# Other places for the norm steps of two feed-forward stages in a transformer layer

**Trace summary.** How to read it: one execution, slowest core, us unless ns; L and a number is a source line. 1 busy time by engine, 2 the same in 40 slices (tenths; PEclk the granted TensorE clock), 3 DMA queues, 4 the chain that set the end, 5 groups by cost and what they waited for, 6 DMA issues and landing times.

```text
span 1882.3 us, 28154 instructions; the slowest of 8 cores (1874.8 to 1882.3 us)
## 1 busy us (share of the span) xinstructions
PE 1750.0 (93%) x8708; PEld 811.0 (43%) x8708; DVE 1089.3 (58%) x1409; ACT 693.8 (37%) x1186; POOL 539.0 (29%) x563
## 2 busy tenths in 40 slices
PE   2779999999999989788899999999999999999999
PEld 1334545545453444332344444444333444444443
DVE  1445446444445677697888788788554544544444
ACT  2540111111124555475766666666544211111110
POOL 4220001000014376365555455455253100000000
PEclk9889999999999999998999999999999999999999
DMA  9914245051512211110535435435484213203013
GB/s 179 238 48 82 38 86 102 16 95 25 94 19 56 57 73 51 52 34 1 119 67 90 98 62 101 93 56 94 68 139 80 46 23 59 40 4 68 0 51 129
DMA packets 39905, 133.28 MB, mean 71 GB/s; under 512 B 4304, under 2 KB 4560, under 8 KB 39120
## 3 DMA queue, kind: packets, MB, share of 16 engines
q0 software_dynamic: 30400, 106.97, 31.6%
q1 hardware_dynamic: 9360, 24.51, 3.8%
HBM read 211.16 MB, written 15.73 MB: 121 GB/s over the span
## 4 chain that ended last, share of the span: by engine, by line
PE 81%; DVE 6%; issue 4%; ACT 3%; DMA 3%; POOL 2%; DVEq 0%; ACTq 0%; POOLq 0%
PE ps L628 17%; PE ps L600 16%; PE ps L595 16%; PE ps L1202 12%; PE ps L1288 5%; PE ps L1305 4%; PE ps L839 3%; DMA arena<-w_ffn_in 2%; DVE tmpf L1327 1%; DVE tmpf L1311 1%; PE ps L1325 1%; PE ps L933 1%; PE ps L1301 1%; PE ps L1302 1%; DVE tmpf L532 1%
## 5 line engine op out<-in xcount | busy, mean ns | idle before, releaser
L632 DVE SCALAR_TENSOR_TENSOR xT<-ps,cols,xT 128x512 f32<-128x512 f32 x384 | 285.4, 750 | 269.7 <-PE ps L628 261.3
L612 ACT ACTIVATE tmpf<-ps 128x512 f32<-128x512 f32 (+1 forms) x198 | 113.2, 572 | 739.2 <-PE ps L595 697.0
L1202 PE MATMUL ps<-arena,ring 128*128 128x512 bf16 x1024 | 286.8, 381 | 13.6 <-ACT tmpf L1226 5.5
L614 DVE TENSOR_TENSOR arena<-ps,tmpf 128x512 bf16<-128x512 f32 (+1 forms) x198 | 131.1, 662 | 253.4 <-PE ps L600 190.3
L628 PE MATMUL ps<-arena,ring 128*128 128x512 bf16 (+1 forms) x928 | 238.6, 372 | 11.0 <-DVE xT L632 5.6
L600 PE MATMUL ps<-arena,ring 128*128 128x512 bf16 (+1 forms) x1088 | 245.1, 368 | 0.0
L595 PE MATMUL ps<-arena,ring 128*128 128x512 bf16 (+1 forms) x976 | 218.6, 367 | 0.0
L628 PE MATMUL ps<-arena 128*128 128x512 bf16 (+1 forms) x656 | 173.7, 368 | 0.7 <-DVE xT L632 0.7
L1351 ACT ACTIVATE tbf<-ps 128x512 bf16<-128x512 f32 x256 | 147.0, 599 | 63.4 <-PE ps L1288 44.1
L1202 PEld LDWEIGHTS ps<-arena,ring 128*128 128x128 bf16 x1024 | 99.1, 98 | 144.7 <-issue 32.8
L600 PEld LDWEIGHTS ps<-arena,ring 128*128 128x128 bf16 x1088 | 106.9, 98 | 116.1 <-issue 2.8
(11 more groups left out here) (155 smaller groups left out, 2244.4 us busy)
## 6 DMA issues: line engine op xcount, KB each, us to landing
ring<-w_in POOLq DMA_DIRECT2D x40, 512.0 KB, 6.6
ring<-w_ffn_in POOLq DMA_DIRECT2D x29, 512.0 KB, 8.1
ring<-w_ada POOLq DMA_DIRECT2D x27, 512.0 KB, 14.6
xT<-x POOLq DMA_DIRECT2D x8, 1024.0 KB, 52.6
ring<-w_ab POOLq DMA_DIRECT2D x16, 512.0 KB, 5.3
ring<-w_o POOLq DMA_DIRECT2D x16, 512.0 KB, 6.0
out<-xT SPq DMA_DIRECT2D x32, 256.0 KB, 2.5
arena<-w_ffn_in POOLq DMA_DIRECT2D x15, 512.0 KB, 8.3
```

The source lines that it names most:

```text
L612: P.op("act", lambda e: e.activation(out=tmpf[:, sg, 0:n], in_=ps[pg][:, 0:n], func=AF.Silu), reads=[ps_b[pg]], writes=[tmpf_b[sg]])
L614: P.op("dve", lambda e: e.tensor_tensor(out=act[pa][:, jj, 0:n], in0=ps[pu][:, 0:n], in1=tmpf[:, sg, 0:n], op=ALU.mult), reads=[ps_b[pu], ...
L632: P.op("dve", lambda e: e.scalar_tensor_tensor(out=b["xsl"](m), in0=ps[po][:, 0:n], scalar=cols[:, b["ig"], m:m + 1], in1=b["xsl"](m), op0 ...
L1202: ins = e.matmul(ps[bank][:, 0:512], w3[:, k, c0:c0 + 128], rhs(k), start=(k == 0), stop=(k == nk - 1))
```

**Starting point.**

| | before |
|---|---|
| time, median of 3 runs | 1901.16 us (1882.88 to 2072.66) |
| the profiled execution's own time | 1883.87 us |
| its span on the slowest core | 1882.3 us (all cores: 1874.8 to 1882.3) |
| TensorE busy | 1750.0 us, 93% of the span |
| VectorE busy | 1089.3 us, 58% |
| ScalarE busy | 693.8 us, 37% |
| GpSimd busy | 539.0 us, 29% |
| mean granted TensorE clock, core 5 | 0.984 |

**Computes.**

```python
def _rmsnorm(t, g):
    t32 = t.astype(jnp.float32)
    r = t32 * lax.rsqrt(jnp.mean(t32 * t32, axis=-1, keepdims=True) + EPS)
    return (r * g.astype(jnp.float32)).astype(t.dtype)
def _modulate(h, shift, scale):
    return h * (1.0 + scale) + shift
def _swiglu(h, w_in, w_out):
    gate, up = jnp.split(h @ w_in, 2, axis=-1)
    return (jax.nn.silu(gate) * up) @ w_out
...
        x = x + 0.5 * g1 * _swiglu(_modulate(_rmsnorm(x, norm_ffn1[i]), sh1, sc1),
                                   w_ffn1_in[i], w_ffn1_out[i])
        ctx = ctx + 0.5 * cg1 * _swiglu(_modulate(_rmsnorm(ctx, norm_ffn1[i]), csh1, csc1),
                                        w_ffn1_in[i], w_ffn1_out[i])
...
        h = _modulate(_rmsnorm(x, norm_mix[i]), sh2, sc2)
        hc = _modulate(_rmsnorm(ctx, norm_mix[i]), csh2, csc2)
...
        x = x + 0.5 * g3 * _swiglu(_modulate(_rmsnorm(x, norm_ffn2[i]), sh3, sc3),
                                   w_ffn2_in[i], w_ffn2_out[i])
```

**Modification.** It moves the letters of the placement texts. In the first FFN's first group, the norms of the second and the fifth block (`blocks` 1 and 4) take the form without `add`: squares in turn on ScalarE and VectorE, and eight ones-matmuls in place of two. The third block's first squares go into the last slot of the block two before it, its second ones-matmul from the sixth slot of the block before it to the third, its Ln from the sixth to the fourth, all its products from the eighth to the fifth. The fourth block's second ones-matmul and its last products come one slot earlier; the fifth block's Ln comes two slots earlier. In the last group, the mixer's norms `j0` and `j4` start one slot later, so that the Ln stands in the last slot, behind the block's last Silu, and their products start one slot later. In the second FFN the sums of squares for block 2 are on VectorE in place of GpSimd, and the first products stand one slot later.

```diff
         plan0 = {}
-        place(plan0, 0, ffn_job(blocks, 1, 0, add="dve"), "||q0123|q456|o0 q7|o1 l|p0123|p4567")
+        place(plan0, 0, ffn_job(blocks, 1, 0), "||q0123|o0 q4567|o1|l|p0123|p4567")
         fast = dict(pr=("dve", "pool", "dve", "dve", "pool", "dve", "dve", "dve"),
                     aff=("act", "act", "pool", "act", "act", "pool", "act", "act"))
-        place(plan0, 1, ffn_job(blocks, 2, 1, **fast), "q01|q23|o0|q4567||o1 l||p01234567")
-        place(plan0, 2, ffn_job(blocks, 3, 0), "q0123|o0 q4567||o1 l|p01|p23|p45|p67")
-        place(plan0, 3, ffn_job(blocks, 4, 1, add="dve"), "q0123|q456|o0 q7||o1 l|p01|p234|p567")
+        j = ffn_job(blocks, 2, 1, **fast)
+        place(plan0, 0, j, "|||||||q0123")
+        place(plan0, 1, j, "o0|q4567|o1|l|p01234567")
+        place(plan0, 2, ffn_job(blocks, 3, 0), "q0123|o0 q4567|o1|l|p01|p234|p567|")
+        place(plan0, 3, ffn_job(blocks, 4, 1), "q0123|o0 q4567|o1|l|p01|p23|p45|p67")
         place(plan0, 4, dict(x=lambda _: None), "")
         j0, j4, j1 = p1_job(0, 0), p1_job(4, 1), p1_job(1, 5, tts=(6, 7))
         plan_last = {}
-        place(plan_last, 2, j0, "q01|q23|q45|q6|o0 q7||o1 l")
+        place(plan_last, 2, j0, "|q01|q23|q45|q6|o0 q7||o1 l")
         plan_last[(3, 0)] = [lambda: inherit(hA_b, ffn1_blocks[0]["hb"])]
-        place(plan_last, 3, j0, "p0|p1|p2|p3|p4|p5|p6|p7")
-        place(plan_last, 3, j4, "q01|q23|q45|q6|o0 q7||o1 l")
+        place(plan_last, 3, j0, "|p01|p2|p3|p4|p5|p6|p7")
+        place(plan_last, 3, j4, "|q01|q23|q45|q6|o0 q7||o1 l")
         plan_last[(4, 0)] = [lambda: inherit(hB_b, ffn1_blocks[1]["hb"] + ffn1_blocks[2]["hb"])]
-        place(plan_last, 4, j4, "p01|p23|p45|p67")
+        place(plan_last, 4, j4, "|p01|p23|p45|p67")
         place(plan_last, 4, j1, "q01|q23|q45|q6|o0 q7||o1")
...
         plan2 = {}
         for bi in (2, 3):
-            j = ffn_job(ffn2_blocks, bi, bi % 2, add="pool")
+            j = ffn_job(ffn2_blocks, bi, bi % 2, add="dve" if bi == 2 else "pool")
             place(plan2, bi - 2, j, "|q01|q23|q45|q6|o0 q7||o1 l")
-            place(plan2, bi - 1, j, "p01|p2|p3|p4|p5|p6|p7")
+            place(plan2, bi - 1, j, "|p01|p23|p4|p5|p6|p7")
```

**After the run.** The edit saved 0.71% of the run time.

The changed kernel takes 1874.42 us (median of 20 runs, 1861.82 to 1998.91) against 1882.89 us for the kernel before (median of 20 runs). The ratio is 0.9929 with a 95% interval of 0.9901 to 0.9957: faster by about 13 us.

A forecast was written before the change was run, and what follows sets the result against it. TensorE was taken to bound the kernel, through waits and the lowered clock after them. Gains of 18.5 us less 2 to 2.5 us gave net 16 us off 1883.87 us: 1868 us, 8 chances in 10 for 1852 to 1889 us.

The forecast's parts named there:

- The fifth block of the first FFN: At 136.65, TensorE's 5.61 us wait for VectorE's residual update: Ln two half units earlier removes most of it, 6 us.
- The last group: At 593.04, TensorE's 4.41 us wait for a product after a queued Silu: the Ln moves behind that Silu, 6 us.
- The second FFN: Fifth stretch, 5.5 us lost: the chain keeps GpSimd's sums and the late products, so the gain is 2 us.
- The third and fourth block: First FFN: earlier Ln, but products ahead of a needed Silu, 1 us; ones-matmul and products half to one unit earlier, 3.5 us.
- The cost: Twelve more ones-matmuls, half of them 256 wide, a full one some 0.24 us: 2 to 2.5 us against the gain.
- The rival that didn't come: Third block's held-up Silu outweighs the earlier Ln, VectorE's fuller queue moves waits: 7 us lost, 1891 us; no own chance given.

**Why the prediction was right, and where its steps were not.**

The forecast was 1868 us, 16 us off the profiled execution's 1883.87 us, within 1852 to 1889 us. The time is 1874.42 us; the profiled execution takes 1866.26 us, 17.6 us less. The direction, the size and the range held. By places the prediction gave the first group 8 to 8.5 us net, the last group 6 and the second FFN 2; they gained 8.6, 6.1 and 4.9 us.

**The main cause.** In three places the steps of a norm's chain (squares, ones-matmul, Ln and Exp, products) stood in the in-order queues ahead of steps that TensorE needed soon: a Silu, its product, a residual update, and in the second FFN the next norm's squares too. The change puts the chain's steps where they hold up less. With the first group's new texts alone, that group fell from 99.4 to 90.7 us and the time from 1882.12 to 1873.96 us (1872.86 us in the traced execution, against 1866.26 with the whole change), with the other two places where they were; the last group adds 6.1 us and the second FFN 4.9 us. A good part of each gain is the clock: behind a long wait eight matmuls took 3.62 us, at half clock, in place of 1.89 us. Two windows of the kernel before show it, the first right behind the second FFN's wait of 3.37 us, the second a few us later (length, busy us of TensorE's matmuls and loads, VectorE, ScalarE and GpSimd, granted clock, DMA share, GB/s); the clock is 0.50, that is 1.2 GHz, and then 1.00, 2.4 GHz:

```profile
1453.40:1456.50 3.10, 3.10 (x8) 1.16 (x9) 0.27 (x1) 2.38 (x3) 0.56 (x1) 0.50 0.03 5
1460.00:1463.00 3.00, 3.00 (x16) 1.35 (x15) 1.09 (x2) 2.39 (x3) 0.77 (x1) 1.00 0.00 0
```

The Trainium skill, "PSUM — Partial Sum Buffer", section "Engine vs sequencer instructions", says that the queues of ScalarE, VectorE and GpSimd are strictly first in, first out. The traces agree: in the changed kernel the last two Silus of the second block ran only at 84.38 us, behind the third block's last affine steps (scale and shift, the end of a product), although their matmuls had started at 73.20 and 74.94 us.

**The fifth block of the first FFN: right size, wrong lever.** The prediction expected 6 us from the wait of 5.61 us for the residual update, because "its Ln now comes two half units earlier". The loss around it, length less busy time times clock, fell from 7.7 to 2.7 us. But the Ln's slot moved by one half unit, not two, and that move is none in ScalarE's queue, since no other step of ScalarE stands between the two slots. With the Ln and the products put back and the ones-matmul left early, TensorE waited 2.94 us, and from the fourth block's first matmul to the fifth's it took 32.2 us against 31.3 in the changed kernel. With the second ones-matmul put back too, the wait was 5.61 us again, as before, the stretch took 36.9 us and the kernel 1869.8 us. It is the ones-matmul's place in TensorE's own queue, two half units earlier, that lets the Ln start 3.5 us sooner (8.4 against 4.9 us ahead of the conditioning matmuls, line 372, that follow the fourth block's). That the squares are no longer summed on VectorE does nothing by itself: with the new form and the old places the old wait was back. It may still be what allows the early place, since the last of those sums began at 118.97 us in the kernel before and the place comes at 118.48 us there; that was not tried. So it was luck that the 6 us came about: the move that was named for them changes nothing in ScalarE's queue.

**The last group: right, but not by the Ln alone.** The prediction gave 6 us to "the Ln moves behind that Silu". The stretch from the last conditioning matmul (line 372) to the mixer's first fell by 6.06 us, from 51.52 to 45.46. With the Ln alone moved, the wait of 4.41 us became 0.69 us, yet the stretch fell by only 2.5 us, to 48.99: the first products now followed the Ln at once, and five more waits of 0.61 to 1.07 us came in. In all TensorE waited 4.7 us there, 4.85 us before; what was gained is the clock, with 1.89 us in place of 3.62 us for the eight matmuls soon after the wait. With the squares and ones-matmuls a slot later as well the stretch took 47.70 us, with the first products a slot later too 45.46 us, and the waits left are 1.54 us in all. So each of the three moves brought a part of the 6.1 us, and the Ln alone, which the prediction named, less than half.

The Trainium skill, "ScalarE: Activation LUTs", section "What ACT_TABLE_LOAD costs", gives about 1283 ns for a table load and 1380 ns for a drain, 2.66 us for each switch. The rows agree on the first, 1.28 us, and show no drain beside it: in the changed kernel's second FFN the Exp that began at 1417.60 us took 0.63 us, the load for the next Silu started at 1418.24 us and the Silu itself at 1419.54 us, 1.30 us for the switch.

**The second FFN: the term that was mis-sized.** The prediction gave this stretch 2 us, as "the chain keeps GpSimd's sums and the late products". It gained 4.9 us. TensorE's wait for GpSimd's sum did stay in the main, 2.14 us of 3.37. Two small waits of 0.41 and 0.26 us went as well. The rest is the clock, which no longer fell behind the wait: 1.89 us in place of 3.62 us for the block's first eight matmuls, 1.03 in place of 1.88 us for the next four, and 0.38 in place of 0.58 us for the ones-matmul, 2.8 us together. The 2 us leave out that a wait a little shorter can spare the whole slow stretch behind it. What did it was the first products a slot later: with them alone put back, there and in the last group, the second FFN took 49.07 us again; with the sums alone put back on GpSimd it stayed at 44.24 us. The rows show the way, first those of the kernel before, then those of the changed one (the second block's first matmul, an affine step, the block's first Silu, the first square of the fourth block's norm):

```profile
1427.90 1.89 PE L604 MATMUL ps<-arena,ring 128*128 128x512 bf16 x8
...
1432.21 0.81 ACT L534 ACTIVATE arena<-tmpf,cols 128x512 bf16<-128x512 f32 x1 [1.36 <-DVE tmpf L532]
...
1434.33 0.60 ACT L612 ACTIVATE tmpf<-ps 128x512 f32<-128x512 f32 x1
...
1437.80 0.61 ACT L508 ACTIVATE pt<-xT 128x512 f32<-128x512 f32 x1
```

```profile
1415.22 1.89 PE L604 MATMUL ps<-arena,ring 128*128 128x512 bf16 x8
...
1419.54 0.60 ACT L612 ACTIVATE tmpf<-ps 128x512 f32<-128x512 f32 x1
...
1423.01 0.61 ACT L508 ACTIVATE pt<-xT 128x512 f32<-128x512 f32 x1
```

With the first product's affine step ahead of it the Silu ran 6.43 us after the block's first matmul, without it 4.32 us; the squares, whose sum on GpSimd TensorE later waits for, stand behind the Silu in the same queue and began 9.90 and 7.79 us after that matmul.

**The third and fourth block.** The prediction gave the third block 1 us and the fourth 3.5 us. For the third it named a new wait, for a Silu behind all eight products, and the trace has it: 8.05 us in one piece, in place of 4.91 us and two shorter ones. The loss around the third block's start went from 9.7 to 9.1 us, that of the fourth block's stretch from 6.6 to 3.7 us. The sizes agree. But the fourth block's ones-matmul and some of its products come half a unit earlier, none a whole unit, as the prediction had it; and no run changed the third or the fourth block's text alone, so what brought these two parts is not shown.

**The cost.** The twelve more ones-matmuls were priced at 2 to 2.5 us. The six in the first block don't show: from the first to the second block it took 18.22 us before and 18.15 us after. The other six are within the 31.3 us of the fourth block. The mixer's 808.9 and 810.6 us, before and after, are no cost of the change that can be told from chance: between the eight cores of one execution with the last group's Ln alone moved, the same stretch took from 804.4 to 811.6 us.

**The rival that didn't come.** A kernel slower by 7 us was to follow if the third block's held-up Silu cost more than the earlier Ln gave. From the second to the third block it did cost 2.9 us more, 23.82 against 20.96, but from the third to the fourth it took 4.3 us less.

**What to carry to other kernels.**

Where side work is placed between the steps of a main loop, write down each engine's queue and look at the whole chain, not at its slowest step alone: a step put in another slot with nothing of its engine between the two hasn't moved at all, and a step moved alone can land on its successor. Look for the operation that releases the chain, which may stand in TensorE's queue, as the ones-matmul did. Price a wait on TensorE with the low clock behind it: 1.9 us less waiting was worth 4.9 us where the clock then stayed up.

**What the runs showed of the hardware that was not expected.**

In the last group, with the Ln alone moved, six waits of 0.61 to 1.07 us within 30 us, 4.7 us in all, left the clock at full speed, where the kernel before's one wait of 4.41 us was followed by eight matmuls of 3.62 us.

Whether the clock falls is not settled by the length of the wait alone. At the same place of the second FFN the changed kernel waited 2.14 us and ran on at full clock. The kernel with the fifth block's Ln and products put back waited 2.15 us there, and its next eight matmuls took 3.07 us in place of 1.89:

```profile
1435.53 0.38 PE L521 MATMUL ps<-pt,cbf_sb 128*128 128x512 bf16 x1 [2.15 <-POOL pt L512]
1435.75 3.07 PE L604 MATMUL ps<-arena,ring 128*128 128x512 bf16 x8
1438.61 1.58 PE L628 MATMUL ps<-arena 128*128 128x512 bf16 x4
```

On all eight cores of that execution the stretch from the third to the fourth block took 22.40 or 22.41 us, and on all eight of the changed kernel 20.71 or 20.72 us, 1.7 us apart, though this part of the program is the same in both. With the ones-matmul put back too, again the same program there, it was 20.72 us. One execution of each was traced; what decides it was not tried.
